# All key slabs in two parts, half a convolution block moved from VectorE to ScalarE and GpSimd, and another order at the second normalisation

### What does this kernel compute?

```python
def decoder_layer(x, conv_ctx, pool_ctx, mem_k, mem_v, pos0, ...):
    h = x @ w_in + b_in                                   # 1024 -> 3 * 512
    a, g, p = jnp.split(h, [D_CONV, 2 * D_CONV], axis=-1)
    u = a * jax.nn.sigmoid(g)
    o_conv, conv_new = conv_branch(u, conv_ctx, conv_w, conv_b, gn_g, gn_b)   # depthwise, 31 taps, group norm, silu
    o_pool, pool_new = pool_branch(p, pool_ctx, pos0, pool_w, pool_scale)
    mix = jnp.concatenate([o_conv, o_pool], axis=-1) @ w_out
    x = layer_norm(DN_ALPHA * x + mix, ln1_g, ln1_b)
    x = layer_norm(DN_ALPHA * x + cross_attn(x, mem_k, mem_v, xq_w, xo_w), ln2_g, ln2_b)
    f = jnp.square(jax.nn.relu(x @ w1 + b1)) @ w2 + b2    # 1024 -> 4096 -> 1024
    return layer_norm(DN_ALPHA * x + f, ln3_g, ln3_b), conv_new, pool_new

def mem_kv(mem, xk_w, xv_w):                              # mem: 256 x 1024
    k = (mem @ xk_w).reshape(B, M, X_HEADS, X_HEAD_DIM)
    v = (mem @ xv_w).reshape(B, M, X_HEADS, X_HEAD_DIM)
    return k, v
```

### What was edited?

K0 and K1 are now split as the other keys are, so all keys and values are in the list of slabs without scale, and the slots of the parts turn otherwise. Taps 16 to 30 of block 2 go from VectorE to ScalarE (products) and GpSimd (sums, in a buffer of their own), ahead of block 3; VectorE joins the two halves. VectorE's and ScalarE's programs are put in another order around it, and the memory rows and their parts no longer share addresses with the first tokens. At the second normalisation the split that follows XO2 comes after the squares of the first four blocks.

```diff
--- before
+++ after
@@ -69,9 +69,8 @@
 
 PLAIN_PAIRS = (0, 2, 4, 7, 10, 13)
 PLAIN = [S_OF[name] for name in ("Q2", "XO7") + tuple(f"H{2 * pair + i}" for pair in PLAIN_PAIRS for i in range(2))]
-FIRST_SPLIT_KEY = 2
-UNSCALED = [n for n in KV if n >= S_OF[f"K{FIRST_SPLIT_KEY}"]]
-SPLIT = [n for n in range(N_IN, NSLAB) if n not in PLAIN and (n not in KV or n in UNSCALED)]
+UNSCALED = KV
+SPLIT = [n for n in range(N_IN, NSLAB) if n not in PLAIN]
 SCALED = [n for n in SPLIT if n not in UNSCALED]
 V_LOWS = 3
 RING = 10
@@ -90,9 +89,9 @@
 SPLITS = 6
 MORE_SPLITS = 3
 
-SPLIT_SLOT = [0, 1, 2, 3, 4, 5, 0, 1, 2, 3, 4, 5, 6, 7, 0, 1, 2, 3, 4]
+SPLIT_SLOT = [0, 1, 2, 3, 4, 5, 0, 1, 2, 3, 4, 5, 0, 1, 6, 7, 2, 3, 4, 5, 0]
 FIRST_TURN = len(SPLIT_SLOT)
-SPLIT_SLOT += [(8, 5, 6, 7, 0, 1, 2, 3, 4)[(i - FIRST_TURN) % (SPLITS + MORE_SPLITS)] for i in range(FIRST_TURN, len(SPLIT))]
+SPLIT_SLOT += [(8, 1, 6, 7, 2, 3, 4, 5, 0)[(i - FIRST_TURN) % (SPLITS + MORE_SPLITS)] for i in range(FIRST_TURN, len(SPLIT))]
 
 LAST_BY_DVE = 2, 3
 LAST_BY_POOL = 6, 7
@@ -143,15 +142,16 @@
 
 
 CONV_BY_DVE = 0, 1, 2
-CONV_BY_POOL = 3,
 HALF_TAPS = 16
 
 
-TAP_ORDER = [(i, k) for i in CONV_BY_DVE for x in range(HALF_TAPS) for k in (x, HALF_TAPS + x) if k < TAPS]
-assert len(set(TAP_ORDER)) == len(TAP_ORDER) == len(CONV_BY_DVE) * TAPS
-
-PRODUCTS = [(i, k) for i in CONV_BY_POOL for k in range(TAPS)]
-ADDED = [(i, k) for i, k in PRODUCTS if k]
+TAP_ORDER = [(0, k) for x in range(HALF_TAPS) for k in (x, HALF_TAPS + x) if k < TAPS]
+TAP_ORDER += [(i, k) for x in range(HALF_TAPS) for i, k in ((1, x), (1, HALF_TAPS + x), (2, x)) if k < TAPS]
+
+PRODUCTS = [(2, k) for k in range(HALF_TAPS, TAPS)] + [(3, k) for k in range(TAPS)]
+BEGINNING = (2, HALF_TAPS), (3, 0)
+ADDED = [tap for tap in PRODUCTS if tap not in BEGINNING]
+assert len(set(TAP_ORDER + PRODUCTS)) == len(TAP_ORDER) + len(PRODUCTS) == CB * TAPS
 PRODUCT_SLOTS = 8
 
 COLS = {}
@@ -228,6 +228,7 @@
     early_cols = at("early_columns", [P, 2 * EARLY], f32)
     half = at("half", [P, 4, T], f32)
     late_rows = half[:, 3]
+    second_half = total[:, 0:TP]
     full_h = at("full_h", [P, 4, T], f32)
 
     def product_slot(i, k):
@@ -245,12 +246,13 @@
     first = place[0]
     hidden_r = at("hidden", [P, FB, 2, T], f32r)
     hidden_16 = at("hidden16", [P, FB, T], f16)
-    mem = at("mem", [P, NB, NMEM], f32, first)
-    memr = at("mem_high_low", [P, NB, 2, NMEM], f32r, first + 8192)
-    v_low = at("v_low", [P, V_LOWS, SLAB], f32r, first + 24576)
-    from_groups = at("from_groups", [P, P], f32, first + 36864)
+    first_in = at("first_in", [P, NB, TX + WITH_X * P], f32, windows)
+    memory = windows + 4 * NB * (TX + WITH_X * P)
+    mem = at("mem", [P, NB, NMEM], f32, memory)
+    memr = at("mem_high_low", [P, NB, 2, NMEM], f32r, memory + 8192)
+    v_low = at("v_low", [P, V_LOWS, SLAB], f32r, memory + 24576)
+    from_groups = at("from_groups", [P, P], f32, memory + 36864)
     states = at("states", [P, NSTATES], f32, first + 38912)
-    first_in = at("first_in", [P, NB, TX + WITH_X * P], f32, first + 22528)
     dk = at("sample_k", [P, NB, NMEM], f32, first)
     dv = at("sample_v", [P, MB, D], f32, first + 8192)
     prob = at("prob", [P, HEADS, NMEM], f32, first + 16384)
@@ -488,25 +490,19 @@
             end(name, ins)
 
 
-        pe.wait_ge(sem("mem_in"), 16)
         for j in range(NB):
             name = f"K{j}"
             n = S_OF[name]
             begin(name)
-            if n in UNSCALED:
-                pe.wait_ge(*high_done(n))
-                for h in range(2):
-                    if h:
-                        pe.wait_ge(sem("mem_low"), 2)
-                    for k in range(NB):
-                        pe.matmul(ps(name)[:, 0:NMEM], block_of(high_slot(n), k), memr[:, k, h], start=k + h == 0, stop=False)
-                pe.wait_ge(*low_done(n))
+            pe.wait_ge(*high_done(n))
+            for h in range(2):
+                if h:
+                    pe.wait_ge(sem("mem_low"), 2)
                 for k in range(NB):
-                    ins = pe.matmul(ps(name)[:, 0:NMEM], block_of(low_slot(n), k), memr[:, k, 0], start=False, stop=k == NB - 1)
-            else:
-                pe.wait_ge(*arrived(n))
-                for k in range(NB):
-                    ins = pe.matmul(ps(name)[:, 0:NMEM], block_of(slab_at(n), k), mem[:, k], start=k == 0, stop=k == NB - 1)
+                    pe.matmul(ps(name)[:, 0:NMEM], block_of(high_slot(n), k), memr[:, k, h], start=k + h == 0, stop=False)
+            pe.wait_ge(*low_done(n))
+            for k in range(NB):
+                ins = pe.matmul(ps(name)[:, 0:NMEM], block_of(low_slot(n), k), memr[:, k, 0], start=False, stop=k == NB - 1)
             end(name, ins)
 
         def v_slab(part, i):
@@ -537,7 +533,7 @@
 
         v_slab(0, 0)
         pe.wait_ge(sem("consts_in"), 48)
-        pe.wait_ge(sem("conv_joined"), len(CONV_BY_DVE))
+        pe.wait_ge(sem("conv_joined"), 3)
         pe.wait_ge(sem("tap_added_by_pool"), len(ADDED))
         pe.wait_ge(sem("sample_conv_done"), 1)
         for name, a, n in (("GM", 0, TP), ("GMs", C_COLS - ST, ST)):
@@ -927,9 +923,12 @@
             for _ in range(min(count, len(products))):
                 i, k = products.pop(0)
                 weight, moved = col("conv_w", i * TAPS + k), u[:, i, k:k + TP]
+                if (i, k) in BEGINNING:
+                    act.wait_ge(sem("u_done"), 2 * i + 2)
                 if k == 0:
-                    act.wait_ge(sem("u_done"), 2 * i + 2)
                     ins = act.activation(conv[:, i, 0:TP], moved, ACT.Identity, scale=weight, bias=col("conv_b", i))
+                elif (i, k) in BEGINNING:
+                    ins = act.activation(second_half, moved, ACT.Copy, scale=weight)
                 else:
                     n = ADDED.index((i, k))
                     if n >= PRODUCT_SLOTS:
@@ -982,23 +981,26 @@
 
         for i in range(CB):
             gate_of(i)
-            if i == CB - 1:
-                tap_products(8)
-        for g in range(PB):
-            if g == PB - 1:
-                act.wait_ge(sem("mem_in"), 16)
-                memory_high(0)
-            pool_in(g)
-            if g < PB - 1:
-                tap_products(4)
+            if i == CB - 2:
+                tap_products(5)
+        tap_products(10)
+        pool_in(0)
+        act.wait_ge(sem("mem_in"), 16)
+        memory_high(0)
+        pool_in(1)
         memory_high(1)
+        split_high()
+        pool_in(2)
+        split_high()
+        pool_in(3)
         halo = pin[:, :, CTX - PCTX:CTX]
         act.wait_ge(sem("p_done"), 2 * PB)
         act.activation(halo, halo, ACT.Copy, scale=col("halo")).then_inc(sem("pool_halo_cleared"), 1)
-        tap_products(4)
+        split_high()
+        tap_products(3)
         for j in range(NB):
             k_out_of(j)
-            split_high((2, 2, 1, 2, 1, 1, 1, 3)[j])
+            split_high((1, 1, 2, 1, 2, 1, 1, 3)[j])
             if j == 1:
                 act.wait_ge(sem("u_done"), 2 * CB)
                 act.wait_ge(sem("conv_state_in"), 1)
@@ -1062,6 +1064,8 @@
                     act.wait_ge(*freed(f"{name}{j}"))
                 both = slice(j, j + len(blocks))
                 act.activation(squares[:, both], z[:, both], ACT.Square).then_inc(sem(f"ln{n}_squared"), 1)
+                if n == 2 and j == FIRST_BLOCKS - 2:
+                    split_highs_after("XO2")
                 if n == 2 and j == FIRST_BLOCKS + 1:
                     act.wait_ge(sem("states_sent"), 16)
                     for first in range(FIRST_BLOCKS):
@@ -1146,8 +1150,8 @@
         attended(3)
         split_highs_after("Q6")
         split_highs_after("Q7")
-        for j in range(3):
-            split_highs_after(f"XO{j}")
+        split_highs_after("XO0")
+        split_highs_after("XO1")
         warm(ACT.Sqrt)
         ln_squares(2, "XO")
         ln_deviation(2)
@@ -1208,9 +1212,10 @@
 
         for n, (i, k) in enumerate(ADDED):
             pool.wait_ge(sem("tap_product"), PRODUCTS.index((i, k)) + 1)
-            if k > 1:
+            if n:
                 pool.wait_ge(sem("tap_added_by_pool"), n)
-            pool.tensor_tensor(conv[:, i, 0:TP], conv[:, i, 0:TP], product_slot(i, k), ALU.add).then_inc(sem("tap_added_by_pool"), 1)
+            to = conv[:, i, 0:TP] if i == 3 else second_half
+            pool.tensor_tensor(to, to, product_slot(i, k), ALU.add).then_inc(sem("tap_added_by_pool"), 1)
 
         def add_rows(n, name):
 
@@ -1368,8 +1373,10 @@
 
         def join(i):
 
-            dve.wait_ge(sem("conv_done"), TAPS * (CONV_BY_DVE.index(i) + 1))
-            tt(conv[:, i, 0:TP], conv[:, i, 0:TP], tap_sum(i, HALF_TAPS), ALU.add).then_inc(sem("conv_joined"), 1)
+            dve.wait_ge(sem("conv_done"), max(n for n, tap in enumerate(TAP_ORDER) if tap[0] == i) + 1)
+            if i == 2:
+                dve.wait_ge(sem("tap_added_by_pool"), TAPS - HALF_TAPS - 1)
```

(29 more changed lines are left out.)

### Where does the old version spend its time?

One profiled execution on the slowest core, in us unless ns is written; L12 is line 12 of the kernel. 1 busy time (PEld: TensorE's weight loads), 2 busy tenths in 40 slices (PEclk: granted clock), 3 DMA queues, 4 the chain that ended last, 5 costly groups with the idle time before them and its releaser, 6 DMA issues.

```text
span 252.7 us, 5564 instructions; the slowest of 8 cores (246.5 to 252.7 us)
## 1 busy us (share of the span) xinstructions
PE 236.9 (94%) x2059; PEld 224.2 (89%) x2059; DVE 205.2 (81%) x419; ACT 167.9 (66%) x345; POOL 65.8 (26%) x108
## 2 busy tenths in 40 slices
PE   6899999999999999999996699999999999999980
PEld 6899999998789988986896699999999999999970
DVE  0179999996987999989897197997889799997914
ACT  2022799947999657957743877886898866667213
POOL 0000478700230335700400250220121000310724
PEclk9999999999999999999999589999999999999997
DMA  6999999998999982299999926976999999995002
GB/s 147 291 309 354 320 343 328 314 315 260 309 292 325 332 295 82 83 259 324 325 331 313 359 84 215 284 285 202 276 338 331 334 332 337 347 276 233 0 0 86
DMA packets 18938, 66.76 MB, mean 264 GB/s; under 512 B 2112, under 2 KB 3136, under 8 KB 18528
## 3 DMA queue, kind: packets, MB, share of 16 engines
q1 hardware_dynamic: 18768, 66.28, 81.6%
q10 hardware_dynamic: 144, 0.14, 0.2%
HBM read 65.42 MB, written 0.99 MB: 263 GB/s over the span
## 4 chain that ended last, share of the span: by engine, by line
PE 62%; DVE 16%; ACT 8%; DMA 8%; issue 3%; POOL 1%; POOLq 0%; SPq 0%; DVEq 0%; ACTq 0%
PE bank L575 22%; PE bank L579 10%; PE bank L603 6%; DMA late_slabs<-slabs_in 6%; DVE w_low L1337 4%; PE bank L487 4%; DVE v_low L1335 3%; DVE bank L1390 3%; DMA first_in<-first_rows_in 2%; PE bank L475 2%; PE bank L524 2%; PE bank L525 2%; PE bank L531 2%; PE bank L854 2%; PE bank L780 1%
## 5 line engine op out<-in xcount | busy, mean ns | idle before, releaser
L961 ACT ACTIVATE w_high<-ring 128x1024 fp32r<-128x1024 f32 x72 | 72.9, 1049 | 12.5 <-PE bank L579 6.2
L1337 DVE SCALAR_TENSOR_TENSOR w_low<-ring,w_high 128x1024 f16<-128x1024 f32 x58 | 71.5, 1264 | 5.6 <-ACT w_high L961 5.1
L575 PE MATMUL bank<-tokens_b,w_high 128*128 128x264 f32 x216 | 35.0, 299 | 0.0
L575 PE MATMUL bank<-hidden,w_high 128*128 128x264 f32 x256 | 33.5, 287 | 0.0
L575 PEld LDWEIGHTS bank<-hidden,w_high 128*128 128x128 f32 x256 | 31.7, 188 | 0.0
L575 PEld LDWEIGHTS bank<-tokens_b,w_high 128*128 128x128 f32 x216 | 28.7, 189 | 0.2
L1390 DVE SCALAR_TENSOR_TENSOR bank<-conv_in,par,bank 128x128 f32<-128x128 f32 x84 | 22.7, 350 | 0.4
L487 PE MATMUL bank<-first_in,ring 128*128 128x162 f32 (+1 forms) x160 | 21.5, 295 | 0.0
L487 PEld LDWEIGHTS bank<-first_in,ring 128*128 128x128 f32 x160 | 21.3, 189 | 0.2 <-DMA ring<-slabs_in 0.2
L575 PE MATMUL bank<-tokens_a,w_high 128*128 128x264 f32 x120 | 17.7, 293 | 0.1
L1335 DVE TENSOR_TENSOR v_low<-ring,w_high 128x1024 fp32r<-128x1024 f32 x14 | 17.3, 1259 | 0.3 <-ACT w_high L961 0.3
(11 more groups left out here) (192 smaller groups left out, 483.6 us busy)
## 6 DMA issues: line engine op xcount, KB each, us to landing
ring<-slabs_in SPq DMA_DIRECT2D x94, 512.0 KB, 10.9
kT<-slabs_in SPq DMA_DIRECT2D x8, 512.0 KB, 10.1
v<-slabs_in SPq DMA_DIRECT2D x8, 512.0 KB, 12.0
late_slabs<-slabs_in SPq DMA_DIRECT2D x4, 512.0 KB, 13.6
first_in<-first_rows_in SPq DMA_DIRECT2D x3, 418.0 KB, 6.6
mem<-memT_in SPq DMA_DIRECT2D x1, 1024.0 KB, 19.4
sample_k<-dec_k_in SPq DMA_DIRECT2D x1, 1024.0 KB, 7.5
sample_v<-dec_v_in SPq DMA_DIRECT2D x1, 1024.0 KB, 8.8
```

What stands on the lines that cost most here:

```text
L575: return pe.matmul(ps(name)[:, 0:2 * T], block_of(high_slot(n), k % NB), t[0][:, k].rearrange("p s n -> p (s n)"), start=start, stop=stop)
L961: act.activation(high_slot(n), slab_at(n), ACT.Copy, scale=1.0 if n in UNSCALED else UP).then_inc(sem("w_high_done"), 1)
L1337: stt(low_slot(n), slab_at(n), UP, high_slot(n).bitcast(f32), ALU.mult, ALU.subtract)\
```

### How long did it take before?

| | us |
|---|---|
| median of 2 runs (253.15 and 255.31) | 254.23 |
| the profiled execution's own time | 254.5 |
| its span in the profile, slowest core | 252.7 |
| busy: TensorE matmul / VectorE / ScalarE / GpSimd | 236.9 / 205.2 / 167.9 / 65.8 |
| chain that ended last: TensorE / VectorE / ScalarE / DMA | 62% / 16% / 8% / 8% |
| DMA: bytes, mean rate | 66.76 MB, 264 GB/s |

### What was expected?

TensorE was taken as the path, streaming through the key slabs and waiting for squares at the second normalisation. Gains of 1.2 + 2.1 + 0.8 = 4.1 us turn 254.2 into 250.1 us, range 248.2 to 252.8.

### Did it help?

Run time went up by 1.6%.

The changed kernel takes 258.37 us (median of 11 runs, 257.11 to 268.56), the kernel before 254.23 (10 runs). The ratio is 1.0165 with a 95% interval from 1.0133 to 1.0198: some 4.2 us slower, where 4.1 us faster were forecast. One run of each (268.56 and 279.05 us) fell in a slower state, with a lower granted clock on some cores, and the ratio leaves those out. The profiled executions took 257.19 and 254.5 us, 2.7 us apart, so they show about two thirds of the difference.

The account below looks back on a forecast made before the run.

Parts of the forecast that it names:

- the extra additions: Beside the key slabs: 14 more additions for GpSimd, a price on engines beside TensorE, with no term of their own.
- the strongest way to the other side: Group means wait for GpSimd's 44 additions, ending after 61 us, and ScalarE is late: costs some 4 us against 2, giving 256.
- The prediction's 0.65 us: GpSimd's additions, in the case for a slower kernel: each of the 44 was taken at 0.65 us or more.
- The gain of 1.2 us at the keys: Key slabs on TensorE: splitting both plain ones gives back about 1.3 us, counted as 1.2 for the first slab's later start.
- The second normalisation: Squares of the first four blocks made while the slab is under way; TensorE starts at about 139.0, 2.1 us less.
- 0.8 for the clock: Second normalisation: a shorter pause may spare part of the 0.50 granted clock from 140 to 146 us, 0.8 us.
- The step that the slab's landing moves along with the rest: Second normalisation: the slab's landing should move along with the ring's earlier release; no size of its own.

### Why was the prediction wrong?

The main cause: the kernel became slower because TensorE's group means of the convolution, which needed no wait before, wait for the 44 additions on GpSimd (30 before), which end at 65.0 us instead of 49.6 (median of the 8 cores). That opens a pause of 3.4 us, and TensorE runs at half clock behind it, for another 1.7. It is shown by a kernel with the same work in which ScalarE makes 12 of the products earlier: it took 0.9968 of the kernel before instead of 1.0165, 5 us less, without pause and at full clock (254.2 and 258.4 us, each against its own runs of the kernel before, 254.9 and 254.2).

- **The step that failed: the extra additions were taken as work beside the path.** Their load was named, but nothing was put into the sum for it, and the case in which they end after 61 us and hold up the means stood only as the strongest way to the other side, at 256 us, outside the stated range of 248.2 to 252.8. It is what happened. It has two parts. First the feed: ScalarE's program is in order, and its first products of block 3 stand behind the wait for the memory rows, two splits of these and three of keys, so GpSimd stood 7.4 us (31.1 to 38.5). Then the pace: additions take 0.56 to 0.60 us beside VectorE's taps, 0.53 beside an idle VectorE, but about 1.3 each beside its wide subtractions (four in 5.2 us from 56.9 to 62.1). The prediction's 0.65 us is the mean busy time of sixteen of the 30 additions of before, without the gap to the next one. On the slowest core of the kernel before, 30 additions took 22.2 us, 0.74 each, and ended at 49.9; 14 more at that pace end at 60.2, against 61.3 for the start of the means, so next to no slack was left. In the changed kernel the additions began at 22.9; at 0.74 each they would have ended at 55.5, with the pause of 7.4 at 62.9, and the slower pace beside the wide subtractions makes the rest of the 65.2. By this count, without the pause they would have ended at 57.8, ahead of the 62.1 at which TensorE was ready. The Trainium skill, "SBUF — State Buffer", section "Who interferes with whom", says that a VectorE instruction with both inputs in SBUF contends with a GpSimd instruction that reads SBUF, and one with at most one input there, outside the 2-port modes, does not. The trace agrees: the wide subtractions read two tensors in SBUF, the taps one in SBUF and one in a PSUM bank.
- **The gain of 1.2 us at the keys is a loss of 0.65.** It was worked out from 3.5 us for a plain slab and 2.83 for a split one. The 3.5 is a mean busy time, which overlaps with the next instruction; from start to start a plain slab takes 3.36 us and a split one 2.87 where nothing is late, so two of them give back 1.0 us. A split slab also needs its parts in time: K1 took 3.8 and K4 3.5 us, 1.6 us more, because their low parts came late. With K0 and K1 plain and nearly all else as changed, the eight key slabs took 24.25 us; with all split, 24.90. The missed term is that VectorE has no slack there (23.9 of 24 us busy from 36 to 60, and 23.7 in the kernel before), although it gave 15 taps away. With the taps back on VectorE and the keys split, one low part was 4.3 us late, or 3.1 with the low parts spread among the taps, and the kernel took 259.6 or 259.8 us. Against the normalisation's order alone (ratio 0.9897), the half block without split keys costs 2.9% (1.0182), the split keys without the half block 3.0% (1.0196), both together 2.7% (1.0165). These are prices in the orders that were tried: with 12 products earlier, both together cost 0.7% (0.9968).
- **The second normalisation was right.** Forecast were 2.1 us for squares that no longer wait behind a late slab and a table load, and 0.8 for the clock. Put alone into the kernel before, that order took 252.5 us against 254.9 (0.9897, 0.9851 to 0.9944), 2.6 us of the 2.9. The step that the slab's landing moves along with the rest held, as far as the start of its split shows it: 3.55 us behind the start of the normalisation before (1.2 to 4.9 over the cores), 3.46 after (2.6 to 4.2), on the median core.
- **The price of the half clock was left out where it fell.** A pause spared at the normalisation was priced, one made ahead of the means was not. Behind the pause of 3.3 us the granted clock was 0.56 on the slowest core, nearly its lower level of 1.2 GHz, in the six microseconds that followed (0.54 to 0.79 over the eight cores), and a product took 0.43 us instead of 0.23. With filler matmuls in the pause the clock stayed at 1.00, the stretch from the means to the second normalisation shrank from 73.1 to 71.4 us, and the kernel took 257.6 us (ratio 1.0101 instead of 1.0165). The Trainium skill, "TensorE: Matmul & The Clock Gate", Part 1, has the clock follow how busy the array has been recently; the trace agrees, with full clock behind filled time and half clock behind an idle one.

Not settled: whether an order exists in which split keys gain. With the products made earlier the kernel is still 0.7% behind the normalisation's order alone (0.9968 against 0.9897), which has K0 and K1 plain and the half block on VectorE.

### What carries over to other kernels?

When work moves to an idle engine, sum that engine's new end from the pace it has beside its neighbours, not from its best duration, and compare it with the moment at which the consumer starts; the slack is the gap between the two, here 11.4 us before the change, and not the engine's idle share. Look also at who feeds it: an in-order program that waits for a transfer starves every engine behind it, and moving 12 cheap instructions ahead (six before that wait, six among the splits behind it) was worth 5 us here. When a change has several parts, test them one by one: one of the three carried all the gain, and the other two, as they were ordered, cost more than it brought.

### What did the runs show of the hardware?

- GpSimd's 128x128 addition has two paces: 0.53 us (six in 3.2 us, VectorE idle) and 1.3 us (four in 5.2 us, beside VectorE's 128x1024 subtractions). Beside VectorE's multiply-adds from PSUM it takes 0.56 to 0.60. Beside wide subtractions mixed with the pooling sums, four took 6.6 us with K0 and K1 plain.
- A wait can stand as "issue" in the profile although an engine ends it: 3.3 us on each of the eight cores, with the last addition 0.2 us ahead of the means every time. The engine's own timeline shows what the wait's row does not.
- The granted clock near a pause of TensorE, over six microseconds each, on the slowest core: 0.50 around the end of one of 4.1 us (kernel before, second normalisation), 0.56 behind one of 3.3 us, 0.72 around one of 1.8 us (the new order at the normalisation alone), 1.00 around one of 1.3 us (changed kernel). The length alone does not fix it: behind nearly the same pause ahead of the means the eight cores had 0.54 to 0.79.
